# Up projections of three MLP quarters with the activations stationary, by seven products

### Which function is being tuned?

```python
D_MODEL, SEQ, D_FF = 2048, 256, 4 * 2048

def reference(x, mem, ..., g_mlp, w_up, w_down, g_final):
    ...
        u = jnp.einsum('bsd,df->bsf', rms_norm(x, g_mlp[l]), w_up[l])
        x = x + jnp.einsum('bsf,fd->bsd', jnp.square(jax.nn.relu(u)), w_down[l])
    return rms_norm(x, g_final)
```

### Which lines change?

The up projections of the first three quarters take the form that down has: activations stationary, two groups of 1024 features, the first quarter of the contraction by seven products. A quarter is now four groups, up 0, up 1, down 0, down 1. The sums of tokens for up are made once (`part_x`); the fourth quarter stays as it was. `hidden` now comes out with the tokens on the partitions, so it is turned by TensorE: 16 transposes of 128x128 for each up group, eight at a time, each issued behind one long matmul of the next group. relu and square are made by ScalarE on 128x1024 before the turn, with the norm's factor as a scale by token. The turned block is copied by ScalarE (high part) and subtracted by VectorE (low part), and for the first block ScalarE also copies it to `quad`, from which VectorE makes the sums of tokens for down. The first group's parts of x2 are made while the cross attention's output still runs, and the norm's sum moves into it. The up weights are now loaded in pieces of 512 columns, as down's are.

The diff, cut to its core (the same changes of names and counters elsewhere are left out):

```diff
-            def up(q, i, s, ready=None, between=None):
-                job_of(mlp(q, i), JOB_MLP + s, OUT_MLP + s, part_a, ready, between=between)
+            def turn_blocks(q, group, n):
+                for j in range(4):
+                    for t in range(QT):
+                        yield nc.tensor.transpose(hidden_turned[:, j, t * P:(t + 1) * P],
+                                                  by_token[:, t, (4 * n + j) * P:(4 * n + j + 1) * P], ident)
+            def r_half(q, group, h, n, unit, opened, turns=()):
...
-                        mm(out[:, :], part_b[:, kt, 0, tokens], high, start=opens, stop=False)
-                        mm(out[:, :], part_b[:, kt, 0, tokens], low, start=False, stop=False)
-                        last = mm(out[:, :], part_b[:, kt, 1, tokens], high, start=False, stop=ends)
+                        mm(out[:, :], part[:, kt, 0, tokens], high, start=opens, stop=False)
+                        turned = next(turns, turned)
+                        mm(out[:, :], part[:, kt, 0, tokens], low, start=False, stop=False)
+                        turned = next(turns, turned)
+                        last = mm(out[:, :], part[:, kt, 1, tokens], high, start=False, stop=ends)
+                        turned = next(turns, turned)
+                if turned is not None:
+                    turned.then_inc(group_turned, 1)
                 last.then_inc(half_done, 1)
...
+            def products(q, group, turns):
+                s_half(q, group, H_SUMS, bank[1], sum_of(group, 0), ends=True)
+                pe.wait_ge(common_moved, q * 4 + (group + 1))
+                s_half(q, group, H_SUMS + 1, bank[0], sum_of(group, 2), ends=True)
+                if turns:
+                    pe.wait_ge(turned_low, turned_before(q, group) + 1)
+                if group == 1:
+                    pe.wait_ge(turned_moved, q + 1)
+                s_half(q, group, H_SUMS + 2, bank[2], sum_of(group, 1), ends=True)
+                s_half(q, group, H_SUMS + 3, extra[2], block_of(group, 1, 1), opens=False, done_by=2)
+            def mlp_group(q, group):
+                steps, turns = group_steps(q, group), group in (1, 2)
...
                 for n in range(4):
-                    r_half(q, g, 3, n, 1)
+                    turning = turns and n == 2
+                    if turning:
+                        pe.wait_ge(square_made, turned + 2)
+                        pe.wait_ge(turned_low, turned)
+                    r_half(q, group, 3 + n, n, 1, (0, 1), turn_blocks(q, group, 0) if turning else ())
+                products(q, group, turns)
...
                 for n in range(4):
-                    r_half(q, g, H_B, n, 2)
+                    turning = turns and n == 1
+                    if turning:
+                        pe.wait_ge(y_step, steps + (1 if is_up(group) else 2))
+                    r_half(q, group, H_B + n, n, 2, (), turn_blocks(q, group, 1) if turning else ())
...
+            # ScalarE
+            def relu(q, group, t):
+                act.wait_ge(y_step, group_steps(q, group) - 1 + t)
+                nc.scalar.activation(by_token[:, t, :], common[:, 2 * t:2 * t + 2, :].rearrange("p a c -> p (a c)"),
+                                     ACT.Relu, scale=factor[:, F_X2, T + t:T + t + 1]).then_inc(relu_made, 1)
+            def hidden_high(q, group, n):
+                tile = 8 * (group - 1) + 4 * n
+                act.wait_ge(group_turned, turned_before(q, group) + n + 1)
+                if tile == 0:
+                    nc.scalar.activation(quad[:, :, :], hidden_turned, ACT.Copy).then_inc(turned_moved, 1)
+                nc.scalar.activation(part_b[:, tile:tile + 4, 0, :], hidden_turned, ACT.Copy).then_inc(turned_high, 1)
...
+                r_first(q, group, 3)
+                if turns:
+                    hidden_high(q, group, 0)
+                rest_of_group(q, group)
...
+            # VectorE
+            def rest_of_group(q, group, ahead, late_sums=False):
...
+                s_sum(q, group, 0)
+                s_sum(q, group, 1)
+                if group == 1:
+                    sums_of_tokens(quad[:, :, :], q * 4 + 4)
+                for n in (2, 3):
+                    if late_sums:
+                        sum_of_weights(q, group, n)
+                    s_sum(q, group, n)
...
+            def mlp_group(q, group, ahead=next_group):
+                for n in range(1, 4):
+                    sum_of_weights(q, group, n)
+                    r_first(q, group, n)
+                if group in (1, 2):
+                    hidden_lows(q, group, 0)
+                if group == 2:
+                    dve.wait_ge(y_clear, 1)
+                rest_of_group(q, group, ahead)
...
+            # VectorE, the first group
+            r_first(0, 0, 2, True)
+            dve.wait_ge(x2_scaled, 4)
+            sums_of_tokens(x2_gained, 0)
+            r_first(0, 0, 3, True)
+            sums_low(part_x, x2s_high, 1, x2s_low)
+            s_tile(0, 0, 2, PLACES[True][0])
+            sum_of_weights(0, 0, 0)
+            sum_of_weights(0, 0, 1)
+            rest_of_group(0, 0, next_group, True)
```

More of the change, by code:

```diff
@@ L307, in _, with load_unit @@
             stream(wco_in, JOB_CO, CROSS)
[L308 to L313, removed]
+            def load_unit(src, q, group, unit, slot, free):
                 for n in range(2):
@@ L623, in _, with grow, next_half @@
                     outputs_a(1)
-            def grow(job, n_out, norm, part, slot, gain, ready, free):
+            def grow(job, n_out, norm, part, slot, gain, ready, free, ahead=None):
+                def next_half(s, half):
+                    if ahead is not None and s >= 2:
+                        ahead(2 * (s - 2) + half)
+                    else:
+                        split(none, job + s + 2, half)
                 for s in range(4):
@@ L631, in grow @@
                         if not late:
-                            split(none, job + s + 2, half)
+                            next_half(s, half)
                         tiles = (4 * s + 2 * half, 4 * s + 2 * half + 1)
@@ L744, in r_tiles @@
[L744 to L777, removed]
@@ new lines, in r_tile, with r_first, move_common @@
+            def r_tile(q, group, h, slot, use, n):
+                if n % 2 == 0:
+                    arrived(q, slot + n // 2, use)
+                group_high(q, group, h, by_kt(slot + n // 2)[:, n % 2 * 2:n % 2 * 2 + 2, :, :])
+            def r_first(q, group, n, first=False):
+                r_tile(q, group, PLACES[first][1][n], SLOT_RA[group % 2], 2 * group, n)
+            def move_common(q, group):
+                act.wait_ge(half_done, group_half(q, group) + 1)
+                act.wait_ge(y_step, group_steps(q, group) - 4)
+                nc.scalar.activation(common[:, 0, :], bank[0], ACT.Copy).then_inc(common_moved, 1)
@@ new lines, in next_group, with rest_of_group @@
+            def next_group(q, group, n):
+                if n < 3:
+                    s_tile(q, group, n, n)
+                else:
+                    r_first(q, group, 0)
+            def rest_of_group(q, group):
+                g, turns = group % 2, group in (1, 2)
+                for n in range(4):
+                    s_sum(q, group, n)
+                if group == 1:
+                    sums_high(part_s, q * 4 + 8, s_high)
+                for n in range(3):
+                    r_tile(q, group, H_B + n, SLOT_RB[g], 2 * group + 1, n)
+                r_tile(q, group, H_B + 3, SLOT_RB[g], 2 * group + 1, 3)
+                r_tile(q, group, H_C, SLOT_RC[g], 2 * group + 1, 0)
+                if turns:
+                    hidden_high(q, group, 1)
+                for n in range(1, 4):
+                    r_tile(q, group, H_C + n, SLOT_RC[g], 2 * group + 1, n)
@@ new lines, in mlp_group @@
+            def mlp_group(q, group, ahead=None):
+                turns = group in (1, 2)
+                if turns:
+                    relu(q, group, 0)
+                r_first(q, group, 1)
+                if turns:
+                    relu(q, group, 1)
+                r_first(q, group, 2)
+                if turns:
+                    for t in range(QT):
+                        relu_square(q, group, t)
+                move_common(q, group)
+                r_first(q, group, 3)
+                if turns:
+                    hidden_high(q, group, 0)
+                rest_of_group(q, group)
+                for n in range(4):
+                    (next_group if ahead is None else ahead)(q, group + 1, n)
@@ new lines, in first_ahead, with last_ahead @@
+            def first_ahead(n):
+                if n < 2:
+                    s_tile(0, 0, n, n)
+                else:
+                    r_first(0, 0, n - 2, True)
+            def last_ahead(q, group, n):
+                split(mlp(3), JOB_MLP + n // 2, n % 2)
+            grow(JOB_CO, OUT_CO, N_X2, part_a, lambda t: t, G_MLP, x2_high, 1, first_ahead)
+            r_first(0, 0, 2, True)
```

(199 more changed lines are left out.)

324 lines of the change are left out of this document (114 added, 210 removed).

### What does the profiler show before the change?

The page is one execution under the profiler, slowest core; times in us unless marked ns, Lnnn a source line. Parts: engine busy times, 40 slices in busy tenths (PEclk is TensorE's granted clock), DMA queues, the critical chain, the costliest instruction groups (busy, mean ns, idle before and its releaser), DMA issues.

```text
span 1197.7 us, 19269 instructions
## 1 busy us (share of the span) xinstructions
PE 1181.8 (99%) x6776; PEld 1035.5 (86%) x6776; DVE 853.0 (71%) x1149; ACT 628.7 (52%) x927; POOL 177.6 (15%) x177
## 2 busy tenths in 40 slices
PE   9999999999999999999999999999999999999996
PEld 7888899999989989888888888888888888888885
DVE  5758766786667967676887666877767787666554
ACT  6445455554645657565544555544656454555442
POOL 2907400030322504300000000000000000000341
PEclk9999999999999999999999999999999999999999
DMA  9664543443644543455456454647454746555541
GB/s 361 251 256 170 205 176 140 149 167 140 231 161 171 186 166 141 145 207 202 175 178 252 176 178 172 211 150 271 175 177 140 274 156 221 189 177 187 199 140 70
DMA packets 51455, 224.43 MB, mean 187 GB/s; under 512 B 3792, under 2 KB 4176, under 8 KB 31696
## 3 DMA queue, kind: packets, MB, share of 16 engines
q1 hardware_dynamic: 50688, 220.22, 51.3%
q10 hardware_dynamic: 720, 3.59, 0.8%
HBM read 221.69 MB, written 2.10 MB: 187 GB/s over the span
## 4 chain that ended last, share of the span: by engine, by line
PE 94%; DVE 3%; ACT 1%; issue 1%; POOL 1%; DMA 1%; SPq 0%; DVEq 0%; ACTq 0%; POOLq 0%
PE bank L1303 16%; PE bank L1300 16%; PE bank L1301 15%; PE extra L1557 6%; PE extra L1559 5%; PE extra L1558 5%; PE bank L1305 4%; PE bank L1307 4%; PE bank L1306 4%; PE bank L1346 3%; PE bank L1348 3%; PE bank L1347 3%; DVE w_low L813 1%; PE bank L1570 1%; PE bank L1572 1%; PE bank L1571 1%
## 5 line engine op out<-in xcount | busy, mean ns | idle before, releaser
L813 DVE TENSOR_TENSOR w_low<-staged,w_high 128x1024 fp32r<-128x1024 f32 x311 | 390.1, 1269 | 145.3 <-ACT w_high L433 133.8
L433 ACT ACTIVATE w_high<-staged 128x1024 fp32r<-128x1024 f32 x304 | 314.5, 1053 | 188.9 <-PE bank L1303 80.4
L1301 PEld LDWEIGHTS bank<-part_a,w_low 128*128 128x128 f32 x1408 | 264.6, 188 | 61.3
L1300 PE MATMUL bank<-part_a,w_high 128*128 128x512 f32 x704 | 281.0, 399 | 1.2 <-DVE w_low L813 1.2
L1303 PE MATMUL bank<-part_a,w_high 128*128 128x512 f32 x704 | 278.5, 396 | 0.0
L1301 PE MATMUL bank<-part_a,w_low 128*128 128x256 f32 x1408 | 276.8, 278 | 0.0
L719 ACT ACTIVATE w_high<-staged 128x1024 fp32r<-128x1024 f32 x114 | 119.1, 1059 | 107.8 <-PE extra L1559 85.6
L1133 DVE TENSOR_TENSOR w_low<-staged,w_high 128x1024 fp32r<-128x1024 f32 x114 | 137.4, 1221 | 32.4 <-ACT w_high L719 31.0
L361 POOL TENSOR_TENSOR squares<-x 128x256 f32<-128x256 f32 (+1 forms) x31 | 36.2, 1168 | 681.8 <-DVE x L1257 658.2
L1300 PEld LDWEIGHTS bank<-part_a,w_high 128*128 128x128 f32 x704 | 133.7, 190 | 2.0 <-DVE w_low L813 1.2
L1303 PEld LDWEIGHTS bank<-part_a,w_high 128*128 128x128 f32 x704 | 131.9, 187 | 0.0
(11 more groups left out here) (201 smaller groups left out, 1803.2 us busy)
## 6 DMA issues: line engine op xcount, KB each, us to landing
staged<-in_wup SPq DMA_DIRECT2D x64, 1024.0 KB, 4.8
staged<-in_wdown SPq DMA_DIRECT2D x64, 1024.0 KB, 5.1
staged<-in_wqk SPq DMA_DIRECT2D x32, 1024.0 KB, 4.8
staged<-in_wv SPq DMA_DIRECT2D x12, 1024.0 KB, 4.9
staged<-in_wbc SPq DMA_DIRECT2D x8, 1024.0 KB, 4.8
staged<-in_wmk SPq DMA_DIRECT2D x4, 1024.0 KB, 4.7
staged<-in_woa SPq DMA_DIRECT2D x4, 1024.0 KB, 4.7
staged<-in_wcq SPq DMA_DIRECT2D x4, 1024.0 KB, 4.9
```

The lines of the kernel that those rows point to most:

```text
L433: nc.scalar.activation(w_high[:, job % 2, cols], staged[:, job % 4, cols], ACT.Copy).then_inc(high_ready, 1)
L813: tt(w_low[:, job % 2, cols], staged[:, job % 4, cols], f32(w_high[:, job % 2, cols]), ALU.subtract).then_inc(low_ready, 1)
L1300: mm(out[:, :], high, both, start=first, stop=False)
L1301: last = mm(out[:, 0:T], low, part[:, slot(kt), 0, :], start=False, stop=False)
```

### How fast was the old version?

| what | value |
|---|---|
| time, median of 3 | 1199.12 us (1199.03 to 1199.39) |
| profiled execution, its own time | 1199.49 us |
| its span | 1197.7 us |
| TensorE busy | 1181.8 us (99%), 6776 matmuls |
| VectorE busy | 853.0 us (71%) |
| ScalarE busy | 628.7 us (52%) |
| granted TensorE clock | 0.998 of full speed |
| DMA | 224.43 MB, mean 187 GB/s |

### Did it help?

New time over old: 1.0092, so slower.

The changed kernel took 1210.21 us (median of 4, 1208.78 to 1211.22), beside 1199.07 us for the kernel before: ratio 1.0092, interval 1.0074 to 1.0109. It is slower by 11.1 us.

The account below looks back on a forecast made before the run. TensorE, 99% busy, bounds the kernel: 13 us saved less 10.6 us of turns leaves about 3 us gained, against 6 to 10 us lost; with waits perhaps partly absorbed, 1202.5 us, 8 in 10 between 1192 and 1211 us.

Parts of the forecast that it names:

- 96 turns: TensorE transposes of hidden between long matmuls, three quarters: 0.11 us each, 10.6 us added in all.
- matmuls of three up quarters: Up projections on TensorE: 84.6 us a quarter by seven products instead of 89 us, saving 13 us over three.
- waits in the turned groups: TensorE at sum products behind the turned block: 1.2 us, then about 1.5 us at the third; near 3 us a quarter.
- waits in the first group: Start of the MLP: token and weight sums stand in the way, perhaps 3 us lost.
- waits of the kernel before that fall away: First group of the MLP: a short wait disappears with the change, set against perhaps 3 us; no size given.
- Bound by TensorE, so its pitch counts: Changed stretch: TensorE is busy 99% of the span, so time from one matmul's start to the next counts.
- the discount: Final sum: 6 to 10 us lost against 3 us gained, but waits may be partly absorbed, so 1202.5 us.
- The other side: Turns hidden between long matmuls cost half of 0.11 us, slack covers waits: some 8 us gained, 1191 us; faster 0.32.

### Why the prediction had the direction right and the size too small

The main cause: the new form of up is shorter on TensorE by about 14 us over three quarters, and it gives more than that back, in two ways. Its 96 turns (the transposes of `hidden`) cost TensorE 0.116 us each, 11.1 us. And TensorE waits for VectorE's low parts at the sum products (the products that take sums of weights) for about 12 us, where the kernel before waited for 2.8 us, both counted from start to start, with the slower start behind each wait; the idle time alone is 9.4 against 1.2 us. With the ready weight sums split ahead of the turned block, and the first group's sums made for 4 of 128 columns only, every turn kept, the kernel took 1198.7 us, level with the 1199.5 us before it; with 84 of the 96 turns left out as well, 1188.9 us. The change as it was made took 1210.2 us.

The measured time lies inside the forecast's range, 0.8 us below its upper end. The account of the stretch from the MLP's start to the fourth quarter, in us, after against before:

| term | forecast | read from the traces |
|---|---|---|
| matmuls of three up quarters | -13 | -13.6 (253.3 against 266.9) |
| 96 turns | +10.6 | +11.1 (0.116 each) |
| waits in the turned groups | near +9 (near 3 in a quarter) | +6.6 (2.2 in a quarter) |
| waits in the first group | perhaps +3 | +5.5 |
| waits of the kernel before that fall away | "short" | -2.8 |
| lower clock after the first group | none | +1.5 |
| sum | +9.6 less the short wait; +3.4 was forecast | +8.3; measured +9.7 |

Of the remainder of 1.4 us, some 0.9 us are late starts of under 0.2 us each and 0.5 us the norm's sum, whose six matmuls take 0.8 us in this stretch where two took 0.3 us. Another 1.2 us were lost at the start of the kernel, outside the change.

- Bound by TensorE, so its pitch counts: right. The matmuls of the changed up groups started 0.227 us apart, as in down.
- Turns at 0.11 us each, taken from two back-to-back transposes of the fourth quarter: right. One behind each long matmul cost 0.116 us. Spreading them hid nothing. The Trainium skill (TensorE: Matmul & The Clock Gate, Part 4: PE-mode transpose) gives about 275 ns for a 128x128 bf16 transpose within a kernel. The mean duration of the float32 one here is 271 ns, near it, but in the stream it put the next long matmul back by 0.116 us only.
- Waits behind the turned block, 1.2 and 1.5 us in a second up group: the mechanism was right, copy, subtract, then the low part, in the order in which VectorE and ScalarE take them; measured 1.1 and 1.0 us, and 0.1 us in the first down group. Changing only that order removed every one of these waits, six of the trace's nine, and brought the time from 1210.2 to 1203.0 us.
- The first group's waits, "perhaps 3 us": the term that was mis-sized. They were 5.5 us. The forecast named the token and weight sums but not that the last two weight sums go by VectorE, ScalarE and VectorE again, during which VectorE idles for 1.1 and 1.2 us. With each sum cut to 4 of 128 columns 2.2 us remained. That the waits of both kinds were near the forecast's 12 us in all is luck: one was put too high by as much as the other was too low.
- The step that was off: the discount. The forecast's own terms, near 3 us of waits in each of three quarters and perhaps 3 us in the first group, are 12 us, less a short wait; against 3 us gained that is up to 9 us slower, about 1208 us. The text wrote "6 to 10 us is lost" instead and then went to the low end, 3.4 us slower, as "the waits may be partly absorbed". Nothing absorbed them: TensorE was 99% busy before, and a wait ahead of its next matmul was paid in full. Between the two traces the reordering took 8.1 us off the stretch, 6.6 us of wait and the 1.5 us of low clock that the other trace does not have.
- The other side, turns at half their price and slack for the waits, near 1191 us: only with most turns left out and the waits taken away did such a time come about, 1188.9 us. With nearly no waits and all turns the kernel gained nothing (1198.7 us).
- The lower clock was not in the sum. In the profiled execution it cost 1.5 us after the first group's three gaps. The traced executions of two kernels with the same gaps kept the full clock there, so it is not a steady cost. But it goes with the gaps: the whole execution's granted clock was 0.996 or less in 15 of 23 executions of kernels with these gaps, in 2 of 18 with the gaps cut from 5.5 to 2.2 us, and in none of the kernel before. The times of the executions follow it.
- The late load at the start, 1.2 us: in the traces of the changed kernel and the five made from it the MLP starts later, at 480.56 to 481.63 us against 480.13 us. Its cause was not tried and stays open.

### What carries over to other kernels?

When a product is turned round so that its result has to be transposed, price the transposes by start-to-start times in a full TensorE stream, and compare that with what the new form saves before anything else: here 11 us against 14 us. An engine that feeds TensorE should get its ready work ahead of its wait for a late block; where the trace shows an engine idle with landed, unsplit data behind it, the order alone may be worth the wait, as it was here (6.6 us). And a small step that goes through two engines and back is to be counted by its round trip, not by its operations.

### What was not expected of the hardware?

A transpose set between two long matmuls costs as much as one of two back to back (0.116 against 0.11 us), though the timeline shows the next long matmul starting 0.02 to 0.03 us after it: that matmul's duration grows from 0.39 to 0.48 us, so the cost stands in its neighbour's row.

The granted clock fell after three pauses (TensorE busy for about half of 500 to 507 us) and matmuls started 0.43 us apart for some 3 us, close to half speed; with the same pauses, to 0.03 us, it did not fall in the traced executions of two other kernels. Over all executions a low clock was common with these pauses and rare with shorter ones, and the time went with it by up to 5 us: of ten executions of the changed kernel with most turns left out the fastest took 1198.1 us at a granted clock of 0.997, the slowest 1203.6 us at 0.994. The Trainium skill (TensorE: Matmul & The Clock Gate, Part 1: The HAM clock gate) says that the gate's watch is not tied to a kernel's start, which would fit that the same pause lowers the clock in one execution and not in another; no run here shows when the gate looks.
